# Setup of a hybrid layer kernel: small loads ahead of the casts, all of the first x tile at once

## Chip, cores, metric

One Trainium2 chip, one program on its 8 cores. Each core computes 2 of the 16 sequences and nothing is exchanged between cores. The metric is the time of one execution in microseconds of the slowest core; the value of a kernel is the median over its runs.

## What is computed

One decoder layer over x (16 sequences, 2048 tokens, width 1024) in float32. From the vector c come six modulation vectors; the first two scale and shift the normalised x. Then follow a mixer with two branches (attention in a window of 128 with a relative position bias, and a gated delta rule over chunks) and a gated MLP with a short convolution.

```
c_act = silu(c)
mod = c_act @ ada_w + ada_b
sh1, sc1, g1, sh2, sc2, g2 = split(mod, 6)
u = rms_norm(x, norm_mix_pre) * (1 + sc1) + sh1
h = x + g1 * rms_norm(hybrid_mixer(u), norm_mix_post)
u = rms_norm(h, norm_ffn_pre) * (1 + sc2) + sh2
out = h + g2 * rms_norm(conv_ffn(u), norm_ffn_post)
```

The inputs of the program are x, c, the weights, a bias table of 32 x 8, and small constants (identity, masks, a selection matrix).

## The kernel before

A core works through 8 tiles of 512 tokens (T), each of 4 blocks (b) of 128 tokens. The order of the work on every engine is written out by hand: a table gives each step (such as xA of tile 0, block 1) a time, and the steps of an engine are issued in the order of these times. `_add_setup` gives the steps of the setup and of tile 0's x their places, all ahead of the table's; `_add_transfers` does so for the loads. An engine executes its list in order, and a step begins with waits on semaphores.

Weights are float32 in HBM. They are cast to bfloat16 by the DMA itself, and such loads are issued by POOL (line 1866, `ld`). They go into a ring of 4 buffers (wr): a load waits until the unit four places back has been used. The order of the first units is kvg (528 KB as bfloat16), dq, q, dk, dv, z (1024 KB each), then ma0, ma1 and so on (768 KB). In tiles 0 and 1 or 2 all units are cast; a unit is then kept in HBM as bfloat16 and later loaded by SP without a cast.

The setup of a core, in the terms of the code:
- **SP** (lines 2100 to 2114) issues seven small loads: cst (256 KB, identity and masks), vec (130.5 KB), rowb and cact (8 KB each, in rows of 64 bytes), which count on the semaphore d_vec; lmask (448 KB), relb and selc (49.5 KB), which count on d_msk. Then two blocks of x (512 KB each, `xn_`, line 2084) into xnb0 and xnb1. It then waits for esb, writes it to HBM (escr, 12 KB), waits for that, and reads it back as Hk (1 MB, in rows of 1024 bytes, overlapping). After that it issues blocks 2 and 3 of x, which wait until PE has transposed blocks 0 and 1 out of the same two buffers, then four loads of xh (`xl`, line 2074), the copy of x for the residual sum, which is first used by `post` after the output projection of the tile. Then come blocks 0 and 1 of tile 1.
- **POOL** (lines 2052 to 2057) sets three constants and issues four casting loads of ada_w for mod vectors 0 and 1 (`ada_load`, line 1871, two of 1024 KB for each vector), then the casts of kvg, dq, q and dk. Then it takes part in the norm of x (`xA`, line 1937: the power -1/2 of the mean square, one small instruction for each block), then dv, the zeroing and preparing of the convolution's edge (`zh`, `cd`), the ada loads of vectors 2 and 3 (`adal`), z.
- **DVE, ACT, PE**: `e8` is first (line 1539, the cast of lmask to mk; line 922, selc times the bias table on PE, whose result esb SP writes out). Then `ada` 0 and 1: for each vector two groups of 8 matmuls (line 910), each followed by a copy to SBUF (line 1523) and 4 small transposes (line 915), at the end an addition (line 1526). `wc` (line 1534) makes the scale. ACT squares and sums a block of x as soon as it is there (`xA`, line 1259); DVE's `xA` (line 1564) stands behind `wc` in its list. `xB` scales a block (ACT line 1264 for even ones, DVE line 1569 for odd ones), `xT` transposes it on PE (line 945, in two halves of two blocks and four steps each) and ACT (line 1275) and DVE (line 1580) take turns in moving the result, scaled and shifted, into uT.
- Then k, v (line 984), the bias matmuls with Hk (line 928), the projections of dq, q, dk and dv with their convolution (line 963 on PE, 1339 and 1641 on ACT and DVE), z (line 1008) and the attention. A projection waits for all of uT. In ACT's list the square of tile 1's block 0 stands between the gates (`g`) and the first convolution piece.

Of the kernel before, what the change touches and what calls it, by code (L numbers as in the profile page):

```python
# [517 lines left out]
def _add_setup():  # L518
# [11 lines left out]
    for at in (pe, act, dve):  # L530
        for n, b in (("xA", range(4)), ("xB", range(4))):
            for i in b:
                if (n, 0, i) in at:
                    at[n, 0, i] = first + 2 + (3 if i > 1 else 0) + (1 if n == "xB" else 0) + 0.1 * i
        for hf in range(2):
            for k in range(4):
                if ("xT", 0, hf, k) in at:
                    at["xT", 0, hf, k] = first + 4 + 3 * hf + 0.1 * k
    for i in range(4):
        pool["xA", 0, i] = first + 2 + (3 if i > 1 else 0) + 0.1 * i  # L540
    for s in range(NSEQ):
# [29 lines left out]
def _add_transfers():  # L571
# [13 lines left out]
    for t in range(NTILES):  # L585
        for b in range(NB):
            if t:
                sp["xn", t, b] = AT["ACT"]["xA", t, b] - 12.0
            sp["xl", t, b] = po["po", "p2", t - 1, b] + 9.0 if t else -1e6 + 20
            sp["out", t, b] = po["po", "p2", t, b] + 3.0  # L590
# [26 lines left out]
def build_program():  # L617
# [24 lines left out]
    with contextlib.ExitStack() as st:  # L642
# [88 lines left out]
        PT = [v3(at_byte(rA, 8192 + 2048 * i, 1024, BF16), 8, 128) for i in range(2)]  # L731
        yat = at_byte(rA, 12288, 512, BF16)
        cvp = [v3(at_byte(rA, 4096 * i, 1024, F32), 2, T) for i in range(3)]
        sqb = [at_byte(rA, 12288 + 1024 * i, 512, BF16) for i in range(3)]
# [23 lines left out]
        def sem(name):  # L758
            return st.enter_context(nc.semaphore(name))

        def sig(name, *marks):
            return Sig(sem(name), list(marks))
# [4 lines left out]
        d_x = [sem(f"d_x{b}") for b in range(NB)]  # L767
        d_xn = [sem(f"d_xn{i}") for i in range(2)]
        d_o = [sem(f"d_o{b}") for b in range(NB)]
        d_w = [sem(f"d_w{i}") for i in range(NSLOT)]  # L770
# [113 lines left out]
        def _(pe):  # L884
# [53 lines left out]
            def xT(t, hf, k2):  # L938
# [4 lines left out]
                for kc in (2 * k2, 2 * k2 + 1):  # L943
                    for b in range(2):
                        i = pe.transpose(out=p[:, (kc % 2) * 256 + b * 128:(kc % 2) * 256 + b * 128 + 128], in_=xnb[b][:, kc * 128:(kc + 1) * 128], identity=ident)  # L945
                i.then_inc(*P_xt.up("t"))
# [285 lines left out]
        def _(act):  # L1232
# [19 lines left out]
            def xA(t, b):  # L1252
                w.wait_ge(d_xn[b % 2], 16 * (2 * t + b // 2 + 1))
                k = SQ_NO["xA", t, b]
                if k:
                    w.wait_ge(*A_sq.at("q", k - 1))
                if t:
                    w.wait_ge(*V_xv.at("v", 4 * (t - 1) + b))
                fn(out=jk, in_=xnb[b % 2][:, :], func=AF.Square, accum_out=pn_ss[:, NB + b:NB + b + 1]).then_inc(*A_sq.up("q"))

            def xB(t, b):
                if b % 2 == 0:
                    w.wait_ge(*G_xr.at("r", 4 * t + b))
                    fn(out=xnb[0][:, :], in_=xnb[0][:, :], func=AF.Copy, scale=pn_r[:, NB + b:NB + b + 1]).then_inc(*A_xb.up("x"))

# [239 lines left out]
        def _(dve):  # L1505
# [60 lines left out]
            def xB(t, b):  # L1566
                if b % 2:
                    w.wait_ge(*G_xr.at("r", 4 * t + b))
                    ts(out=xnb[1][:, :], in0=xnb[1][:, :], scalar1=pn_r[:, NB + b:NB + b + 1], scalar2=None, op0=ALU.mult).then_inc(*V_xb.up("x"))

# [283 lines left out]
        def _(pool):  # L1854
# [199 lines left out]
            pool.memset(ap=mone, constant=-1.0).then_inc(*G_set.up("c"))  # L2054
            w.wait_ge(*G_set.at("c"))
            ada_load(0)
            ada_load(1)
# [7 lines left out]
        def _(sp):  # L2065
# [5 lines left out]
            def xl(t, b):  # L2071
                if t:
                    w.wait_ge(d_o[b], 16 * t)
                sp.dma_start(out=xh[:, b, :], in_=xrow(x, t, b)).then_inc(d_x[b], 16)

# [4 lines left out]
            def xn_(t, b):  # L2080
                n = 2 * t + b // 2
                if n:
                    w.wait_ge(*P_xt.at("t", 4 * n - 1))
                sp.dma_start(out=xnb[b % 2][:, :], in_=xrow(x, t, b)).then_inc(d_xn[b % 2], 16)

# [13 lines left out]

            sp.dma_start(out=cst[:, :], in_=consts).then_inc(d_vec, 16)  # L2100
            sp.dma_start(out=vec[:, :], in_=vecs).then_inc(d_vec, 16)
            sp.dma_start(out=rowb[:, :], in_=bass.AP(rowc.tensor, 0, [[0, 128], [1, 16]])).then_inc(d_vec, 16)
            sp.dma_start(out=cact[:, :], in_=cT).then_inc(d_vec, 16)
            sp.dma_start(out=lm_st, in_=lmask).then_inc(d_msk, 16)
            sp.dma_start(out=raug[0:32, :], in_=relb).then_inc(d_msk, 16)
            sp.dma_start(out=selsb[0:33, :], in_=selc).then_inc(d_msk, 16)
            xn_(0, 0)
            xn_(0, 1)
            w.wait_ge(*V_set.at("esb"))
            sp.dma_start(out=escr, in_=Esb[0:8, :]).then_inc(d_esc, 16)  # L2110
            w.wait_ge(d_esc, 16)
            sp.dma_start(out=Hk, in_=bass.AP(escr.tensor, 0, [[1, 128], [NX, 8], [1, 256]])).then_inc(d_hk, 16)
            xn_(0, 2)
            xn_(0, 3)
            steps = {"ld": ld, "st": keep, "xl": xl, "xn": xn_, "out": out_}
# [77 lines left out]
```

## Time and profile before

| what | us |
|---|---|
| median of 3 runs (2567.69 to 2568.27) | 2567.74 |
| the profiled execution's own time | 2581.3 |
| its span, first to last instruction, slowest of 8 cores | 2579.8 |
| spans of the eight cores | 2538.7 to 2579.8 |

| engine | busy us, share of the span |
|---|---|
| PE (matmul) | 2242.0, 87% |
| DVE | 1624.8, 63% |
| ACT | 1435.0, 56% |
| POOL | 1280.3, 50% |

The page cuts the span into 40 slices of 64.5 us. In the first of them PE is busy two tenths of the time, in the second six, and from the fourth on eight or nine. All rows below are of core 2. Its times count from the first instruction of that core. A queue q0 is that of POOL's loads (the casts), q1 that of SP's. "idle before <-X" in brackets is the time in which an engine stood still before an instruction, and what ended it.

### The profile page before, as it was taken

How to read it: one execution, taken by the hardware profiler on the slowest of the kernel's cores; microseconds unless marked ns; L12 is line 12 of the kernel's file. 1: busy time of each engine (PE TensorE's matmuls, PEld its weight loads, DVE VectorE, ACT ScalarE, POOL GpSimd, SP SyncE). 2: the span in 40 equal slices, each digit the busy share in tenths (PEclk: the TensorE clock that was granted, in tenths of full speed). 3: DMA queues.
4: the chain of work that ended last, by engine and by line, in shares of the span. 5: the costliest groups of instructions: out<-in, count | busy, mean ns of one | idle time of the engine just before them, and what ended most of it. 6: DMA issues, size and time to landing. Idle time of an engine off the chain costs nothing.

```text
span 2579.8 us, 47811 instructions; the slowest of 8 cores (2538.7 to 2579.8 us)
## 1 busy us (share of the span) xinstructions
PE 2242.0 (87%) x13905; PEld 1205.9 (47%) x14138; DVE 1624.8 (63%) x3198; ACT 1435.0 (56%) x3216; POOL 1280.3 (50%) x1309
## 2 busy tenths in 40 slices
PE   2666887898879998999989998999899998997796
PEld 1334534454344554555455554555455544553342
DVE  1565557756487567865687557856687568853451
ACT  1443456744378445764578446755577447842461
POOL 0243245653476626663476436653576436663452
PEclk9877997999989998999989998999989998998787
DMA  9833573577947966475523442334523442334232
GB/s 176 167 56 67 117 140 72 93 140 195 214 94 166 207 200 171 124 196 164 176 100 127 143 167 97 140 110 154 187 83 119 153 168 93 115 114 161 94 112 76
DMA packets 60440, 351.26 MB, mean 136 GB/s; under 512 B 6899, under 2 KB 8092, under 8 KB 33308
## 3 DMA queue, kind: packets, MB, share of 16 engines
q1 hardware_dynamic: 46652, 257.69, 29.0%
q0 software_dynamic: 13536, 90.49, 20.9%
q8 instruction: 123, 2.02, 0.3%
q14 instruction: 129, 1.06, 0.1%
HBM read 390.39 MB, written 48.26 MB: 170 GB/s over the span
## 4 chain that ended last, share of the span: by engine, by line
PE 65%; DVE 13%; issue 9%; ACT 5%; DMA 4%; POOL 3%; DVEq 1%; ACTq 0%; SPq 0%; POOLq 0%
PE ps L963 31%; PE ps L1221 11%; PE ps L1198 3%; PE ps L1171 2%; PE ps L1185 2%; DVE ps L1680 2%; DVE rA L1676 2%; PE ps L1008 2%; DVE rA L1641 2%; DMA wr<-wts 1%; PE ps L953 1%; PE ps L1106 1%; PE ps L945 1%; PE ps L1120 1%; DMA rN<-selc 1%
## 5 line engine op out<-in xcount | busy, mean ns | idle before, releaser
L963 PE MATMUL ps<-uT,wr 128*128 128x512 bf16 x4785 | 1130.7, 385 | 36.3 <-DVE rA L1641 6.2
L963 PEld LDWEIGHTS ps<-uT,wr 128*128 128x128 bf16 x4928 | 472.6, 99 | 567.4 <-issue 108.5
L1221 PE MATMUL ps<-wr,rH 128*128 128x512 bf16 x1357 | 325.5, 386 | 3.7 <-DMA wr<-wts 0.5
L2050 POOL TENSOR_TENSOR rF<-rF 128x511 f32<-128x511 f32 x176 | 222.9, 1269 | 147.5 <-DVE rF L1840 123.4
L2042 POOL TENSOR_TENSOR rH<-rF 128x512 bf16<-128x512 f32 x176 | 223.5, 1271 | 128.4 <-ACT rF L1493 119.9
L1641 DVE SCALAR_TENSOR_TENSOR rA<-ps,vec,rA 128x509 f32<-128x509 f32 (+2 forms) x288 | 211.8, 746 | 68.2 <-ACT hdn L1340 48.1
L1221 PEld LDWEIGHTS ps<-wr,rH 128*128 128x128 bf16 x1408 | 135.7, 99 | 146.7 <-issue 29.5
L2035 POOL TENSOR_TENSOR xh<-xh,rH 128x512 f32<-128x512 f32 x128 | 166.1, 1318 | 35.1 <-DVE rH L1819 32.6
L1762 DVE TENSOR_TENSOR rN<-ps,mk 128x512 bf16<-128x512 f32 x192 | 130.0, 684 | 72.0 <-PE ps L1106 71.5
L1479 ACT ACTIVATE rF<-ps,vec 128x510 f32<-128x510 f32 x176 | 121.6, 691 | 78.0 <-POOL rH L2042 41.8
L1831 DVE SCALAR_TENSOR_TENSOR rF<-ps,vec,rF 128x510 f32<-128x510 f32 x176 | 130.9, 744 | 48.6 <-ACT hff L1480 48.1
L1838 DVE SCALAR_TENSOR_TENSOR rF<-ps,vec,rF 128x510 f32<-128x510 f32 x176 | 130.8, 743 | 46.1 <-ACT rF L1488 45.9
L1418 ACT ACTIVATE rN<-ps 128x512 bf16<-128x512 f32 x160 | 93.6, 601 | 112.3 <-PE ps L1116 112.3
L2022 POOL TENSOR_TENSOR rH<-rH 128x512 bf16<-128x512 f32 x64 | 73.8, 1154 | 163.5 <-DVE rH L1798 157.8
L1484 ACT ACTIVATE rF<-ps,vec 128x510 f32<-128x510 f32 x176 | 121.4, 690 | 52.0 <-PE ps L963 51.1
L1835 DVE SCALAR_TENSOR_TENSOR rF<-ps,vec,rF 128x511 f32<-128x511 f32 x176 | 131.9, 749 | 18.4
L1372 ACT ACTIVATE rA<-rA,nm 128x256 bf16<-128x256 f32 (+1 forms) x256 | 125.9, 497 | 25.3 <-DVE nm L1682 21.9
L1198 PE MATMUL ps<-wr,rH 128*128 128x512 bf16 x496 | 126.2, 409 | 12.5 <-POOL rH L2022 3.3
L2012 POOL TENSOR_TENSOR rN<-rN,half 128x4 f32<-128x4 f32 x32 | 32.8, 1025 | 197.4 <-DVE rN L1782 197.3
L1488 ACT ACTIVATE rF<-ps,vec 128x511 f32<-128x511 f32 x176 | 123.0, 699 | 6.9 <-POOL rF L2050 6.9
L1339 ACT ACTIVATE rA<-ps,vec 128x509 f32<-128x509 f32 x96 | 65.8, 686 | 106.1 <-PE ps L963 106.0
L2027 POOL TENSOR_TENSOR por<-por,half 128x1 f32<-128x1 f32 x64 | 36.8, 575 | 154.3 <-DVE por L1809 93.5
(219 smaller groups left out, 4158.9 us busy)
## 6 DMA issues: line engine op xcount, KB each, us to landing
wr<-wsc_up SPq DMA_DIRECT2D x61, 1024.0 KB, 5.1
wr<-wts POOLq DMA_DIRECT2D x54, 1024.0 KB, 13.2
wr<-wsc_dn SPq DMA_DIRECT2D x22, 1024.0 KB, 4.9
wr<-wts POOLq DMA_DIRECT2D x25, 768.0 KB, 10.7
wr<-wsc_ma SPq DMA_DIRECT2D x22, 768.0 KB, 5.2
wr<-wsc_md SPq DMA_DIRECT2D x22, 768.0 KB, 4.7
xnb<-x SPq DMA_DIRECT2D x32, 512.0 KB, 7.0
xh<-x SPq DMA_DIRECT2D x32, 512.0 KB, 6.6
```

The costliest lines, as they stand in the source:

```text
L963: i = mm(out=p, lhsT=wu[:, kc, c0:c0 + 128], rhs=uT[t % 2][:, kc, :], start=kc == 0, stop=kc == KC - 1)
L1198: i = mm(out=p[:, 512 * hf:512 * hf + 512], lhsT=m1[:, kc, blk(b)], rhs=wo_[:, kc, :], start=kc == 0, stop=kc == KC - 1)
L1221: i = mm(out=p, lhsT=hidT[:, fc, blk(b)], rhs=wd[:, f, :], start=fc == 0, stop=fc == NPAIR - 1)
L1372: i = fn(out=P[:, h, 0:nk], in_=sc[i_ % 2][:, e, 0:nk], func=AF.Exp, bias=nm[g % 2][:, h:h + 1], accum_out=den[g % 2][:, h:h + 1])
L1641: stt(out=acc[:, c % 2, sh:T], in0=p[:, 0:T - sh], scalar=vc(V_DNC, jt * 12 + c), in1=acc[:, c % 2, sh:T], op0=ALU.mult, op1=ALU.add).then ...
L1762: tt(out=S["Z"], in0=pb(f"y{l}"), in1=mk[:, l, :].unsqueeze(1).to_broadcast([128, 4, 128]), op=ALU.mult).then_inc(*VD.up(f"z{l}"))
L1831: stt(out=acc[:, 0, 2:T], in0=p[:, 0:T - 2], scalar=vc(V_FFC, pr), in1=acc[:, 0, 2:T], op0=ALU.mult, op1=ALU.add).then_inc(*V_up.up("g0"))
L1835: stt(out=acc[:, 0, 1:T], in0=p[:, 0:T - 1], scalar=vc(V_FFC, 44 + pr), in1=acc[:, 0, 1:T], op0=ALU.mult, op1=ALU.add).then_inc(*V_up.up(" ...
L1838: stt(out=acc[:, 1, 2:T], in0=p[:, 0:T - 2], scalar=vc(V_FFC, NPAIR + pr), in1=acc[:, 1, 2:T], op0=ALU.mult, op1=ALU.add).then_inc(*V_up.u ...
L2035: i = tt(out=xh[:, b, c0:c0 + 512], in0=xh[:, b, c0:c0 + 512], in1=yt[n % 2][:, c0:c0 + 512], op=ALU.add)
L2042: tt(out=hidT[:, pr, :], in0=ffp[pr % 3][:, 0, :], in1=ffp[pr % 3][:, 1, :], op=ALU.mult).then_inc(*G_hid.up("h"))
L2050: tt(out=acc, in0=acc, in1=fft[pr % 2][:, 1:T], op=ALU.add).then_inc(*G_up.up("v"))
```

## The change

The seven small loads are issued in another order. POOL waits for all seven before it issues its first load. Blocks 2 and 3 of tile 0's x get buffers of their own (xn0, in the region rA, which is otherwise used from the convolution on) and semaphores of their own, so all four blocks are loaded right behind the small loads, ahead of the round trip of esb. The order lists of tile 0's x change: all four xA, then all four xB, then all eight xT. The four loads of xh come behind blocks 0 and 1 of tile 1 in SP's list and wait for the last z projection of tile 0.

```diff
--- before.py
+++ after.py
@@ -531,13 +531,13 @@
-                    at[n, 0, i] = first + 2 + (3 if i > 1 else 0) + (1 if n == "xB" else 0) + 0.1 * i
+                    at[n, 0, i] = first + 2 + (1 if n == "xB" else 0) + 0.1 * i
 ...
-                    at["xT", 0, hf, k] = first + 4 + 3 * hf + 0.1 * k
+                    at["xT", 0, hf, k] = first + 4 + 0.5 * hf + 0.1 * k
 ...
-        pool["xA", 0, i] = first + 2 + (3 if i > 1 else 0) + 0.1 * i
+        pool["xA", 0, i] = first + 2 + 0.1 * i
@@ -586,7 +586,7 @@
-            sp["xl", t, b] = po["po", "p2", t - 1, b] + 9.0 if t else -1e6 + 20
+            sp["xl", t, b] = po["po", "p2", t - 1, b] + 9.0 if t else AT["ACT"]["xA", 1, 1] - 11.9
@@ -730,6 +730,7 @@
+        xn0 = [at_byte(rA, 4096 * i, D, F32) for i in range(2)]
@@ -758,6 +759,9 @@
         def sem(name):
 ...
+        def xnbuf(t, b):
+            return xn0[b - 2] if t == 0 and b > 1 else xnb[b % 2][:, :]
+
         def sig(name, *marks):
@@ -766,6 +770,7 @@
+        d_xn0 = [sem(f"d_xna{i}") for i in range(2)]
@@ -942,7 +947,7 @@
-                        i = pe.transpose(out=p[:, (kc % 2) * 256 + b * 128:(kc % 2) * 256 + b * 128 + 128], in_=xnb[b][:, kc * 128:(kc + 1) * 128], identity=ident)
+                        i = pe.transpose(out=p[:, (kc % 2) * 256 + b * 128:(kc % 2) * 256 + b * 128 + 128], in_=xnbuf(t, 2 * hf + b)[:, kc * 128:(kc + 1) * 128], identity=ident)
 ...
             def pnT(t, kc):
@@ -1250,18 +1255,21 @@
             def xA(t, b):
-                w.wait_ge(d_xn[b % 2], 16 * (2 * t + b // 2 + 1))
+                if t:
+                    w.wait_ge(d_xn[b % 2], 16 * (2 * t + b // 2))
+                else:
+                    w.wait_ge((d_xn if b < 2 else d_xn0)[b % 2], 16)
 ...
-                fn(out=jk, in_=xnb[b % 2][:, :], func=AF.Square, accum_out=pn_ss[:, NB + b:NB + b + 1]).then_inc(*A_sq.up("q"))
+                fn(out=jk, in_=xnbuf(t, b), func=AF.Square, accum_out=pn_ss[:, NB + b:NB + b + 1]).then_inc(*A_sq.up("q"))
 ...
             def xB(t, b):
                 if b % 2 == 0:
 ...
-                    fn(out=xnb[0][:, :], in_=xnb[0][:, :], func=AF.Copy, scale=pn_r[:, NB + b:NB + b + 1]).then_inc(*A_xb.up("x"))
+                    fn(out=xnbuf(t, b), in_=xnbuf(t, b), func=AF.Copy, scale=pn_r[:, NB + b:NB + b + 1]).then_inc(*A_xb.up("x"))
 ...
             def xT(t, hf, k2):
@@ -1566,7 +1574,7 @@
             def xB(t, b):
                 if b % 2:
 ...
-                    ts(out=xnb[1][:, :], in0=xnb[1][:, :], scalar1=pn_r[:, NB + b:NB + b + 1], scalar2=None, op0=ALU.mult).then_inc(*V_xb.up("x"))
+                    ts(out=xnbuf(t, b), in0=xnbuf(t, b), scalar1=pn_r[:, NB + b:NB + b + 1], scalar2=None, op0=ALU.mult).then_inc(*V_xb.up("x"))
 ...
             def xT(t, hf, k2):
@@ -2053,6 +2061,8 @@
             pool.memset(ap=mone, constant=-1.0).then_inc(*G_set.up("c"))
             w.wait_ge(*G_set.at("c"))
+            w.wait_ge(d_vec, 64)
+            w.wait_ge(d_msk, 48)
             ada_load(0)
             ada_load(1)
@@ -2071,6 +2081,8 @@
             def xl(t, b):
 ...
+                else:
+                    w.wait_ge(*P_z.at("z", 3))
                 sp.dma_start(out=xh[:, b, :], in_=xrow(x, t, b)).then_inc(d_x[b], 16)
 ...
             def out_(t, b):
@@ -2078,10 +2090,9 @@
                 sp.dma_start(out=xrow(out, t, b), in_=xh[:, b, :]).then_inc(d_o[b], 16)
 ...
             def xn_(t, b):
-                n = 2 * t + b // 2
-                if n:
-                    w.wait_ge(*P_xt.at("t", 4 * n - 1))
-                sp.dma_start(out=xnb[b % 2][:, :], in_=xrow(x, t, b)).then_inc(d_xn[b % 2], 16)
+                if t:
+                    w.wait_ge(*P_xt.at("t", 8 * t + 4 * (b // 2) - 1))
+                sp.dma_start(out=xnbuf(t, b), in_=xrow(x, t, b)).then_inc((d_xn0 if t == 0 and b > 1 else d_xn)[b % 2], 16)
 ...
             def ld(t, n):
@@ -2097,21 +2108,19 @@
                 sp.dma_start(out=wsc[n], in_=slot(t, n)[:, 0:UNIT_LEN[n]]).then_inc(d_st[UNIT_NO[t, n] % NSLOT], 16)
 ...
-            sp.dma_start(out=cst[:, :], in_=consts).then_inc(d_vec, 16)
-            sp.dma_start(out=vec[:, :], in_=vecs).then_inc(d_vec, 16)
+            sp.dma_start(out=cact[:, :], in_=cT).then_inc(d_vec, 16)
             sp.dma_start(out=rowb[:, :], in_=bass.AP(rowc.tensor, 0, [[0, 128], [1, 16]])).then_inc(d_vec, 16)
-            sp.dma_start(out=cact[:, :], in_=cT).then_inc(d_vec, 16)
-            sp.dma_start(out=lm_st, in_=lmask).then_inc(d_msk, 16)
             sp.dma_start(out=raug[0:32, :], in_=relb).then_inc(d_msk, 16)
             sp.dma_start(out=selsb[0:33, :], in_=selc).then_inc(d_msk, 16)
-            xn_(0, 0)
-            xn_(0, 1)
+            sp.dma_start(out=vec[:, :], in_=vecs).then_inc(d_vec, 16)
+            sp.dma_start(out=cst[:, :], in_=consts).then_inc(d_vec, 16)
+            sp.dma_start(out=lm_st, in_=lmask).then_inc(d_msk, 16)
+            for b in range(NB):
+                xn_(0, b)
             w.wait_ge(*V_set.at("esb"))
             sp.dma_start(out=escr, in_=Esb[0:8, :]).then_inc(d_esc, 16)
             w.wait_ge(d_esc, 16)
             sp.dma_start(out=Hk, in_=bass.AP(escr.tensor, 0, [[1, 128], [NX, 8], [1, 256]])).then_inc(d_hk, 16)
-            xn_(0, 2)
-            xn_(0, 3)
```

## Rows read from the trace of the kernel before

**Rows 1.** Spans of the cores, with the mean granted clock.

```profile
core 2: 2579.8 us, clock 0.925
```

**Rows 2.** Chain of waits, core 2, 0 to 200 us: start, length, what.

```profile
3.88 29.29 DMA rN<-selc
...
59.44 9.96 DMA xnb<-x
...
78.57 2.91 PE ps L963 x7
...
127.54 1.87 PE ps L1008 x4
```

**Rows 3.** Timeline, loads issued by POOL: start, length, engine, line.

```profile
1.87 1.30 POOL L1871 DMA_DIRECT2D rF<-ada_w  x2 [0.61 <-POOL half L2054]
...
3.16 1.07 POOL L1871 DMA_DIRECT2D rH<-ada_w  x2
...
83.98 0.58 POOL L1866 DMA_DIRECT2D wr<-wts  x1 [12.34 <-PE ps L984]
...
97.76 0.53 POOL L1866 DMA_DIRECT2D wr<-wts  x1 [7.85 <-PE ps L963]
```

**Rows 4.** DMA issues (last number: us from issue to landing): consts, fourth ada, first four units, Hk, z.

```profile
cst<-consts SPq DMA_DIRECT2D x1, 256.0 KB, 2.7
...
rH<-ada_w POOLq DMA_DIRECT2D x1, 1024.0 KB, 33.7
...
DMA to landing us min/median/max: 37.7/47.0/56.2
...
rN<-escr SPq DMA_DIRECT2D x1, 1024.0 KB, 19.2
...
wr<-wts POOLq DMA_DIRECT2D x1, 1024.0 KB, 29.5
```

**Rows 5.** Timeline of PE, ACT and DVE, core 2, 36 to 88 us.

```profile
36.98 3.41 PE L910 MATMUL ps<-rF,cactb 128*2 128x512 bf16 x8 [1.28 <-DVE cactb L1519]
...
39.64 1.06 ACT L1259 ACTIVATE jk<-xnb 128x1024 bf16<-128x1024 f32 x1 [16.05 <-DMA xnb<-x]
...
45.68 1.06 ACT L1259 ACTIVATE jk<-xnb 128x1024 bf16<-128x1024 f32 x1 [4.89 <-DMA xnb<-x]
...
48.48 1.89 PE L910 MATMUL ps<-rH,cactb 128*2 128x512 bf16 x8
...
52.07 0.25 DVE L1534 SCALAR_TENSOR_TENSOR wc<-mod,vec 128x8 f32<-128x8 f32 x2
...
54.62 2.79 PE L945 MATMUL ps<-cst,xnb 128*128 128x128 f32 x12 [2.94 <-DVE xnb L1569]
...
59.09 1.00 DVE L1580 TENSOR_SCALAR uT<-ps,wc,mod 128x256 bf16<-128x256 f32 x2 [1.35 <-PE ps L945]
...
77.05 0.99 DVE L1580 TENSOR_SCALAR uT<-ps,wc,mod 128x256 bf16<-128x256 f32 x2 [1.35 <-PE ps L945]
...
86.40 1.06 ACT L1259 ACTIVATE jk<-xnb 128x1024 bf16<-128x1024 f32 x1
```

**Rows 6.** DMA queues (packets, MB, share) in 5:40 twice, 40:50; then stretches.

```profile
q0 software_dynamic: 734, 4.91, 84.5%
q1 hardware_dynamic: 691, 1.46, 14.8%
...
q0 software_dynamic: 226, 1.64, 98.2%
...
55.00:60.00 5.00, 3.50 (x16) 2.73 (x14) 1.91 (x4) 2.04 (x4) 0.00 (x0) 0.50 0.91 173
...
65.00:70.00 5.00, 0.00 (x0) 0.00 (x0) 0.15 (x1) 1.61 (x3) 0.55 (x1) 0.50 0.99 346
...
75.00:80.00 5.00, 3.37 (x12) 2.27 (x14) 1.69 (x4) 1.02 (x2) 0.00 (x0) 0.50 0.18 38
...
140.00:150.00 10.00, 7.39 (x43) 3.20 (x43) 5.21 (x15) 6.79 (x16) 5.06 (x2) 0.53 0.00 0
```

The stretches in rows 6 give busy us and number of instructions for PE, PEld, DVE, ACT and POOL, then the granted clock of PE, the share of the DMA engines and GB/s.

## The prediction

> **What bounds the kernel now.** I read the spans of the cores first, then the waits chain and the timeline of the first 110 us, and last the DMA work by stretch. The slowest core spans 2579.8 us [rows 1]; the profiled execution reads 2581.3 us, 13.6 above the 2567.7 median of the runs. In the chain [rows 2] the reader is to see two waits in which nothing is computed. The small load selc ends the first: it is issued at 3.88 and lands at 33.2. The second is the third and fourth block of x, from 59.44 to 69.4. The first projection starts only at 78.57. After that the chain is compute on PE, DVE and ACT; I found one more wait of an engine for a DMA, the last link shown being PE's start on z at 127.54, about when that matrix lands (97.76 + 29.5 = 127.3) [rows 3, 4]. So what matters is when uT is complete, U = 78.04 (77.05 + 0.99, [rows 5]), and whether everything behind follows it.
>
> Why the small load is slow: POOL starts its casting loads at 1.87 [rows 3], and these fill the DMA engines. From 5 to 40 us the cast queue has 84.5% of the engines' time while SP's queue moves 1.46 MB in 691 packets; alone, casts move 1.64 MB in 10 us, 164 GB/s [rows 6]. SP's packets take turns with the casts' at nearly one to one (691 to 734), so 256 packets of 64 bytes (rowb, cact) cost as many turns as two blocks of x. Two blocks that follow each other land 6.1 us apart (39.64, 45.68) [rows 5].
>
> **The change, part by part.** (a) *Start of the casts.* The seven small loads go in another order but stay seven issues, the last at 3.88 [rows 2]; a load that is alone lands in 2.7 us [rows 4]. With the bytes of the seven (0.93 MB at the 346 GB/s that plain loads reach [rows 6] is 2.7 us, mostly under the issues) POOL's two new waits end at about 7.2; bounds 6.6 and 10. That is 5.3 later than 1.87. Behind the waits on POOL stand four ada loads, four weight loads, then the rsqrt steps of x, which are not due before 48.
>
> The Trainium skill (DMA: Bandwidth & Descriptors, "Anatomy of one DMA") fits a load as about 2.0 us plus its bytes at 436 GB/s, which would end the waits at 3.88 + 2.0 + 2.1 = 8.0 and the whole sum 0.8 us later; for the lone load it gives 2.6, and the trace agrees with 2.7.
>
> (b) *Last quarter of ada.* Before, it is issued at 3.7 (second of the pair at 3.16) and lands 33.7 us later, at 37.4 [rows 3, 4]: 35.5 after the first issue. Most of SP's 1.46 MB were moved beside it [rows 6]. After, it moves about as much: of four blocks of x (2.1 MB, issued from about 4.4 at 0.5 us each) roughly 0.8 MB have landed when the first cast bytes flow at 9.3, 1.3 MB are left, and part of Hk. So 7.2 + 35.5 = 42.7. Casts alone would need 4.19 MB / 164 = 25.6 us, so 7.2 + 2 + 25.6 = 34.8 is the floor; with waits that end at 10 and all of Hk (1.05 MB, 3.0 us at 346 GB/s) on top of the measured case it is 48.5. I take 42.7, the measured case.
>
> By the Trainium skill (DMA: Bandwidth & Descriptors, "Queues, rings and completion order") an engine serves its queues in turn, a packet at a time. Equal turns in time would halve the casts while 1.3 MB of x drain, and cost some 4 us more; the row has the casts at 84.5% beside SP's packets, so I do not add it.
>
> (c) *Vector wc.* Before, all four quarters had landed when PE began at 36.98, so 15.3 us of steps ran back to back. After, each quarter (about 7 us apart) is worked off as it lands, and only the last stands behind 42.7: from its first matmul, 48.48, to wc, 52.31, it took 3.8 us [rows 5]. Those eight matmuls took 1.89 us; the first eight, after an idle PE, 3.41. The granted clock was 0.50 (1.2 GHz) in 55 to 60, right behind a stretch in which PE had mostly stood idle since 50.4 [rows 5, 6], and PE would idle some 3 us between quarters: I take the slow level, 3.8 + 1.5 = 5.3. wc at 48.0 instead of 52.3.
>
> (d) *x to uT.* From wc to the first transpose 2.3 us. The first half took 54.62 to 60.09, 5.5; the second has the same steps, so 5.5 of the 17.95 us from there to 78.04 are its own. The 12.5 us between them go, since all four blocks are squared long before 48: even at 6.1 us each under casts, 1.3 MB are in by 26. Back to back with 1.0 overlapped: 2.3 + 5.5 + 5.5 - 1.0 = 12.3, so U = 60.3, 17.7 earlier. ACT and DVE scale one more block ahead of their first eviction (1.1 and 0.75 us), mostly beside POOL's four rsqrt steps; the evictions of the first half lie beside the transposes of the second, and of that overlap, about 2, I count only 1.0 and leave the rest for these.
>
> (e) *escr and Hk.* The esb copy is ready near 11, SP's escr write stands behind x in the same queue, about 26, then Hk took 19.2 us [rows 4], so 46 to 50; its matmul comes 5 us after U, at 65. Cost nothing; if it came after 65, each us would count in full.
>
> (f) *The next casts.* dk landed 56.2 after its issue (5.8, the last of four), at 62.0, then the cast queue stood idle until dv at 83.98 [rows 3, 4]: DMA share 0.18 in 75 to 80 [rows 6]. After: 7.2 + 60.1 = 67.3 for dk, dv issued at 66.3, so the idle stretch is what pays for the late start. z: casts up to it are 14.2 MB, 86.4 us at 164, plus about 2.7 MB of plain traffic at 346, 7.8 us, from 9.2: 103.4 without any gap, while compute asks for it at 127.5 - 17.7 = 109.8. No wait, but only 6 us of room: a gain beyond 24 cannot pass this point.
>
> (g) *Tile 1's x.* SP issues it behind the last transpose, 1.0 before U. ACT wants block 0 in program order at U + 8.4 (86.40), ahead of its first conv piece. The engines were idle then (0.18 [rows 6]); now dk and dv casts run, so between 6.1 + 2 and 10 (the third block beside dk, 59.44 to 69.4 [rows 2]). Room 9.4. I charge 0.7.
>
> (h) *xh.* Four loads leave their old place behind the third and fourth block of x and wait for the last z projection, about 131. The engines' share is 0.00 from 140 to 150 [rows 6], in the new time 122 to 132, and xh is first touched by the output projection of tile 0, a hundred us on. Cost nothing; the SP queue behind it next holds tile 1's third block, due near 190. With that cover gone 2.1 MB would cost 6 us.
>
> Sum: -17.7 + 0.7 = -17.0. Against the profiled execution 2581.3 - 17.0 = 2564.3; against the median **2550.7 us**, 0.7% faster. (A measurement of this kernel tells about 0.2%, 5 us, from no change.)
>
> **The rivals.** *Casts come early* (0.12): the last quarter near 36 to 38, clock up. Then wc is at 41 and U at 53; z binds, gain 22 to 24: 2544. For it: the floor of (b). Against: Hk and x share that stretch.
> *Casts come late* (0.14): quarter at 48, slow clock, U 65.6, and xn waited for 2 to 4 us: gain 8 to 10, 2559. For it: plain packets cost turns. Against: 35.5 already contains such traffic.
> *The gain is lost later* (0.04): the fixed order lists meet other arrival times and engines wait elsewhere for what an order puts first, until the 17 us are used up; 2563 to 2570. Against: no DMA wait but z, DMA share 0.00 at 140 to 150.
> *Slower by ACT's place in line* (0.03): tile 1's block 0 is served as slowly as the first block before (issued at 6.6 behind selc, landed 39.6, 33 us). It would land at 59.3 + 33 = 92 against 68.7 wanted; ACT, and the conv and k evictions behind it, stop for 23.6: 17.7 - 23.6 = 6 us slower, 2574. It decides from a landing over 27 us after issue. Against: those 33 us were spent behind 64-byte packets and lmask, which now lie before the casts; 6.1 us is what a block itself costs.
> By the Trainium skill (TensorE: Matmul & The Clock Gate, "What's actually happening") the array's default is half rate and only activity lifts it; the first eight matmuls and the 0.50 after a sparse stretch agree. Were it 1.0 throughout, 1.5 us less, still the main case.
> That the change doesn't do what it says is no real case: the casts can't start before the semaphores.
>
> **How the numbers follow.** Main case 0.67, 2550.7, own range 2546 to 2555. The range leaves out 0.04 + 0.03 and the far tails of the first two rivals, takes in their centres and with them the bounds of (b): 2543 to 2561. Faster: 0.67 + 0.12 + 0.12 (of the late case) = 0.91. Same: 0.03 of the lost gain and 0.02 of the late case, 0.05. Slower: 0.03, and 0.01 for a gain more than lost, 0.04.
>
> **What would show it.** The two waits gone from the chain; first cast issue at 6.6 to 10; last ada quarter at 41 to 45 with matmul groups of about 3.4 us spaced by 7; the first k projection near 61; dv issued at about 66; no DMA wait of ACT over 2 us at tile 1's first square; z projections near 110; xh at about 131. Wrong if the last ada quarter lands after 50, if an xn or z wait of over 5 us stands at the 68 to 125 stretch, or if the spacing from the first projection to the end is not the old 2501 us (2579.8 - 78.6) within 4.

## The result, and the profile after

The changed kernel takes 2557.47 us (median of 15 runs) against 2569.93 for the kernel before in the same measurement; run beside run the ratio is **0.9961, 95% interval 0.9947 to 0.9975**. The ratio leaves out the executions in which the cores of one die ran at a lower clock and took 7 to 11% longer (five of the fifteen before, one after), which the medians hold. Of 2567.74 us that is 10.0 us gained, between 6.4 and 13.6. Faster, as forecast, and inside the range of 2543 to 2561, but with 10 of the 17 us: about 2557.7, outside the 2546 to 2555 that the prediction gave its main case. The profiled execution of after reads 2563.25 us, 18.1 less than the 2581.3 of the one before.

First the spans, with each core's mean granted clock. They lie 28 us apart, so that one core against another says little; means over the eight cores are used below where a few us matter.

```profile
core 2: 2538.3 us, clock 0.937
...
core 6: 2561.7 us, clock 0.935
```

The chain of waits of core 6, from 0 to 130 us (start, length, what):

```profile
3.75 5.78 DMA rN<-lmask
...
12.80 9.43 DMA escr<-rN
22.29 46.69 DMA rN<-escr
69.12 5.73 PE ps L933 x8
74.85 10.37 PE ps L968 x48
```

Both waits of [rows 2], selc and the second half of x, are gone. In their place stands one load that the prediction had priced at nothing: `rN<-escr`, Hk, the table that the bias is made from. The timeline of core 6, 0 to 120 us:

```profile
10.13 1.30 POOL L1879 DMA_DIRECT2D rF<-ada_w  x2 [8.88 <-DMA rN<-lmask]
...
12.80 0.29 SPq L2121 DMA_DIRECT2D escr<-rN  x1
...
22.29 0.38 SPq L2123 DMA_DIRECT2D rN<-escr  x1
...
24.10 3.57 PE L915 MATMUL ps<-rF,cactb 128*2 128x512 bf16 x8 [12.03 <-DMA rF<-ada_w]
...
30.33 3.57 PE L915 MATMUL ps<-rF,cactb 128*2 128x512 bf16 x8 [1.17 <-DMA rF<-ada_w]
...
44.06 3.57 PE L915 MATMUL ps<-rH,cactb 128*2 128x512 bf16 x8 [1.74 <-DMA rH<-ada_w]
...
49.52 0.24 DVE L1542 SCALAR_TENSOR_TENSOR wc<-mod,vec 128x8 f32<-128x8 f32 x2
...
59.21 1.02 SPq L2095 DMA_DIRECT2D xnb<-x  x2
59.25 1.00 DVE L1588 TENSOR_SCALAR uT<-ps,wc,mod 128x256 bf16<-128x256 f32 x2 [0.86 <-PE ps L950]
...
60.39 1.89 PE L968 MATMUL ps<-uT,wr 128*128 128x512 bf16 x8 [1.25 <-DVE uT L1588]
...
64.78 0.58 POOL L1874 DMA_DIRECT2D wr<-wts  x1 [12.45 <-PE ps L989]
...
69.12 5.73 PE L933 MATMUL ps<-rN,cst 128*128 128x512 f32 x8 [4.95 <-DMA rN<-escr]
...
75.52 1.06 ACT L1267 ACTIVATE jk<-xnb 128x1024 bf16<-128x1024 f32 x1 [8.31 <-DMA xnb<-x]
...
77.03 0.68 ACT L1347 ACTIVATE rA<-ps,vec 128x509 f32<-128x509 f32 x1 [0.35 <-issue]
```

Read it against the prediction's steps. The casts start at 10.13, the last ada quarter is worked on from 44.06, wc follows at 49.52, and uT is complete at 59.25 + 1.00 = **60.25**, where 60.3 was forecast and 78.04 was before [rows 5]. Up to here all of the gain is there. Then PE stands still for 4.95 us until Hk has landed at 69.0, its eight bias matmuls take 5.73 us, and ACT waits 8.31 us for the first block of tile 1's x, which stands behind Hk in SP's queue. Core 6 has the longest span, but in these two waits it is one of the mild ones: over the eight cores PE waits 4.6 to 14.2 us for Hk (mean 8.3) and ACT 5.9 to 18.5 for that block (mean 12.1). The same on core 6 among the waits between 60 and 640 us (total, times, longest):

```profile
ACT jk L1267 <- DMA xnb<-x: 15.5, 2, 8.3
...
PE ps L933 <- DMA rN<-escr: 4.9, 1, 4.9
```

The DMA queues in 30 to 40 us (packets, MB, share of the engines' time), and the issue of Hk with its time to landing:

```profile
q0 software_dynamic: 195, 1.47, 85.9%
q1 hardware_dynamic: 197, 0.20, 13.0%
...
rN<-escr SPq DMA_DIRECT2D x1, 1024.0 KB, 46.7
```

195 cast packets against 197 of Hk's, one for one, although a cast packet carries 7.5 KB here and one of Hk's 1 KB. Hk reads 8 rows of 256 floats for each of 128 partitions: 1024 packets. At 197 in 10 us they need 52 us; it took 46.7 (48.5 as the mean over the cores). In the kernel before Hk took 19.2 [rows 4], and its issue stands there at 46.98, with the casts running out until 62. The queues of the kernel before, core 2, in 53 to 57 us and then in 57 to 63:

```profile
q0 software_dynamic: 83, 0.61, 80.8%
q1 hardware_dynamic: 110, 0.11, 18.4%
...
q1 hardware_dynamic: 785, 0.88, 71.5%
q0 software_dynamic: 39, 0.21, 19.9%
```

The row of 19.2 us was thus one of a load that moved most of its packets in the last few us, when hardly any cast packets were left to take turns with. By the Trainium skill (DMA: Bandwidth & Descriptors, "Queues, rings and completion order") an engine takes its queues in turn at the granularity of packets; the 195 to 197 agree.

### The profile page after: what moved, and what is told of

The parts are those of the page before. It is cut to its first block, busy times and chain, and to the rows that moved or that the text cites. A ratio compares the mean times of both kernels' runs of the same rounds, so it can differ in the third digit from the quotient of the medians.

```text
span 2561.7 us, 48045 instructions; the slowest of 8 cores (2533.5 to 2561.7 us)
## 1 busy us (share of the span) xinstructions
PE 2248.4 (88%) x14138; PEld 1203.9 (47%) x14138; DVE 1627.0 (64%) x3198; ACT 1434.4 (56%) x3216; POOL 1280.7 (50%) x1309
## 4 chain that ended last, share of the span: by engine, by line
PE 67%; DVE 11%; issue 7%; DMA 7%; ACT 4%; POOL 3%; DVEq 0%; ACTq 0%; SPq 0%; POOLq 0%
PE ps L968 33%; PE ps L1226 11%; PE ps L1203 3%; PE ps L1176 2%; DMA wr<-wts 2%; DMA rN<-escr 2%; DVE ps L1688 2%; DMA wsc_md<-wr 2%; DVE rA L1684 2%; PE ps L1190 2%; PE ps L1111 2%; PE ps L1125 2%; PE ps L1013 1%; PE ps L1121 1%; PE ps L1087 1%
## 6 DMA issues: line engine op xcount, KB each, us to landing
wr<-wts POOLq DMA_DIRECT2D x54, 1024.0 KB, 12.3
wr<-wts POOLq DMA_DIRECT2D x25, 768.0 KB, 11.3
```

## The experiments

Means over the eight cores of the profiled executions, in us. U is when uT is complete; the others are times at which something starts: "bias" the first bias matmul, "conv" ACT's first conv piece, "z" ACT's last z activation of tile 0. The last two columns are against the kernel before.

```
kernel            U     bias   conv   z      z less before   ratio (95%)
before            77.2  82.4   88.2   152.6
changed           59.7  71.9   80.4   141.3  -11.3           0.9961 (0.9947-0.9975)
e_after           59.4  70.9   79.1   140.3  -12.3           0.9960 (0.9937-0.9983)
e_hkrow           61.0  65.6   71.5   135.0  -17.6           0.9943 (0.9922-0.9965)
e_hkact           59.8  73.4   81.2   142.9   -9.7           0.9949 (0.9924-0.9974)
e_zfirst          59.5  68.7   76.5   140.6  -12.0           0.9958 (0.9942-0.9973)
e_smallonly       79.7  85.0   90.8   154.6   +2.0           1.0009 (0.9993-1.0025)
e_nowait          72.0  76.2   82.0   145.1   -7.5           0.9972 (0.9956-0.9988)
e_early_z         60.5  65.8   73.0   136.6  -16.0           0.9948 (0.9935-0.9962)
e_nowait_early_z  78.2  82.1   87.7   152.0   -0.6           1.0003 (0.9990-1.0016)
e_wide            64.1  68.8   74.9   139.1  -13.5           0.9964 (0.9948-0.9980)
e_wide_z          65.4  69.3   75.3   139.2  -13.4           0.9952 (0.9938-0.9967)
e_wide_z_lm       64.3  69.3   75.1   140.1  -12.5           0.9959 (0.9937-0.9980)
e_xhold           59.6  69.6   107.5  169.7  +17.2           1.0087 (1.0053-1.0122)
```

**e_hkrow: the same bytes in 128 rows.** Hk's load reads one row of 8 KB for each partition in place of eight of 1 KB. It takes other places of the table, so the bias of this kernel is another one; bytes, waits and steps are the same.

```diff
-sp.dma_start(out=Hk, in_=bass.AP(escr.tensor, 0, [[1, 128], [NX, 8], [1, 256]])).then_inc(d_hk, 16)
+sp.dma_start(out=Hk, in_=bass.AP(escr.tensor, 0, [[1, 128], [1, 2048]])).then_inc(d_hk, 16)
```

> The changed kernel with one edit: Hk is read back with one row of 8192 bytes for each partition instead of eight rows of 1024 bytes (same bytes, 128 packets in place of 1024; the bias is then read from other places of the table, so the computation of the bias is changed). Theory (packets take turns with the casts, about 22 in a us, so that 1024 of them cost 47 us): Hk lands about 6 to 8 us after its issue, near 30 instead of 69; PE's wait of 4.9 us ahead of the bias matmuls goes, the tile 1 block of x, which stands behind Hk in SP's queue, lands by 68 instead of 73 to 76, and ACT's first conv piece begins near 71 instead of 77. From there up to 6 us earlier, but z then lands no earlier than about 107 and takes part of it back: total 2 to 6 us faster than the changed kernel. Rival (bytes, not packets, set Hk's time beside the casts): Hk still lands after 60 and nothing moves.

Its slowest core, core 1, the issue with its landing and then the timeline:

```profile
rN<-escr SPq DMA_DIRECT2D x1, 1024.0 KB, 14.2
```

```profile
67.18 3.65 PE L933 MATMUL ps<-rN,cst 128*128 128x512 f32 x8
...
70.38 1.06 ACT L1267 ACTIVATE jk<-xnb 128x1024 bf16<-128x1024 f32 x1
...
73.01 0.69 ACT L1347 ACTIVATE rA<-ps,vec 128x509 f32<-128x509 f32 x1 [1.48 <-PE ps L968]
...
111.22 6.29 PE L1013 MATMUL ps<-wr,uT 128*128 128x512 bf16 x16 [3.88 <-DMA wr<-wts]
```

14.2 us where 46.7 were; no bracket stands behind the bias matmuls or ACT's square, so neither waits, and the eight matmuls take 3.65 us instead of 5.73. The first conv piece comes 16.7 us before that of the kernel before, where the changed one has 7.8. On four of the other cores ACT's square still waits, for 0.6 to 2.5 us. So the number of packets, and not the bytes, held both waits. Then z's DMA binds for 3.88 us on this core and for 1.4 to 6.5 on six of the eight; on the changed kernel no core waits there, but in the kernel before they did too (step (f) below). The ratio, 14.6 us of gain with an interval of 9 to 20, holds the 17 of the sum.

**e_hkact: escr and Hk by ACT's queue**, right behind ACT's first steps; x of tile 1 then has SP's queue to itself.

```diff
+w.wait_ge(*V_set.at("esb"))
+act.dma_start(out=escr, in_=Esb[0:8, :]).then_inc(d_esc, 16)
+w.wait_ge(d_esc, 16)
+act.dma_start(out=Hk, in_=bass.AP(escr.tensor, 0, [[1, 128], [NX, 8], [1, 256]])).then_inc(d_hk, 16)
```

> The changed kernel, but escr and Hk are issued on ACT's DMA queue, so that neither stands behind the four blocks of x, and tile 1's x not behind Hk. Theory of packets: escr lands near 15 instead of 22, Hk 47 us later, at 62, ahead of its use at 65.5, and tile 1's first block lands near 67; the first conv piece on ACT near 71 instead of 77; total 2 to 5 us faster than the changed kernel. While x and Hk both drain, three queues take turns and the casts get less: the last ada quarter may land up to 2 us later, which is lost in full. Rival (the cost is the number of packets in the engines, whichever queue): Hk lands at 69 as before and the wait stays.

```profile
rN<-escr ACTq DMA_DIRECT2D x1, 1024.0 KB, 55.1
```

```profile
75.97 5.66 PE L933 MATMUL ps<-rN,cst 128*128 128x512 f32 x8 [12.06 <-DMA rN<-escr]
```

Issued at 20.76, 1.5 us earlier than on core 6 of the changed kernel, Hk lands 55.1 us later and PE waits 12 us for it (core 7; issue and timeline). A landing at 62 and a gain of 2 to 5 us were expected; the wait stays, as the rival there has it. Another queue doesn't lessen the turns, and escr's write of 12 KB holds ACT for 11 us. At z this kernel is 1.6 us behind the changed one; its ratio can't be told from that one's. ACT's wait for tile 1's x was still 5.85 us, so that wait is only in part one for the place behind Hk.

**e_zfirst: z's load issued ahead of the ada loads of vectors 2 and 3**, to see whether z's landing costs anything in the changed kernel.

```diff
     AT["SP"] = sp
+    pool["adal", 2] = pool["ld", 0, "z"] + 0.01
+    pool["adal", 3] = pool["ld", 0, "z"] + 0.02
```

> The changed kernel with z cast ahead of the ada loads 2 and 3 on POOL. Theory (z's landing at 110.1 binds the start of the z projections at 111.4, at least in part): z lands near 93, the first z projection runs before 111 if PE has it next, gain 0 to 2 us against the changed kernel; the ada loads land near 120, ahead of 144, where PE needs them. Rival (the conv chain on DVE ends last there, z is covered): no change within 1 us in the shift after 120. A loss of several us if the ada loads come after 144.

```profile
84.75 0.57 POOL L1876 DMA_DIRECT2D wr<-wts  x1 [17.33 <-PE ps L970]
85.31 1.07 POOL L1881 DMA_DIRECT2D rF<-ada_w  x2
...
87.41 2.08 POOL L1961 TENSOR_TENSOR rA<-dqk 128x512 bf16<-128x512 bf16 x2
...
114.19 3.61 PE L1015 MATMUL ps<-wr,uT 128*128 128x512 bf16 x16 [0.31 <-DVE rA L1651]
```

z lands 8.5 us after its issue instead of 24.3, and PE's start on z is still set by DVE's conv steps (core 2). z at -12.0 against -11.3 and the ratio show no gain. But the move isn't free, so it doesn't test z's load alone. z's load waits for its buffer, and the four ada loads behind it now take 2.1 us of POOL's time before its next step on the q and k pieces (L1961), which in the changed kernel follows z's load directly; PE waits for that step 2.7 us (0.6 on core 6 of the changed kernel). From ACT's first conv piece to its last it is 36.7 us as the mean over the cores, where the changed kernel has 33.3. All kernels here with z's new place have 36.5 to 37.6, and all with the old one 33.3 to 34.7.

**e_after: the changed kernel once more**, on the chip of the first experiments.

> The changed kernel itself on the same chip as the others: ratio to the kernel before 0.995 to 0.997; U (uT complete) near 60.3, Hk landing at 69, first conv piece on ACT at 77, z projections from 111.4.

0.9960. How late Hk is varies: on core 4 of this execution the bias matmuls start at 74.38 and ACT waits 17.13 us for tile 1's x, while on core 7 it waits 2.31. U varies by less (59.4 against 59.7).

**The change in two parts.** e_smallonly is the kernel before with only the new order of the small loads and POOL's waits; e_nowait is the changed kernel without these waits.

```diff
             w.wait_ge(*G_set.at("c"))
-            w.wait_ge(d_vec, 64)
-            w.wait_ge(d_msk, 48)
             ada_load(0)
```

> The kernel before with only the first part: new order of the small loads and POOL's two waits; x in two pairs and xh in their old places. Theory (the parts need each other): wc near 48 to 49, but blocks 2 and 3 of x stand behind Hk in SP's queue, whose 1024 packets take 47 us from about 15, so they land near 68 and 74 and U is 80 to 83, against 77 to 78 before: 2 to 6 us slower than the kernel before. Rival (the early small loads alone bring the gain): U near 73, 4 us faster than before.

> The changed kernel without POOL's two waits (new order of the small loads, all four x blocks at once, xh late): the casts start at 1.9 again. Theory (ahead of the casts' first bytes at about 4 the 64-byte packets are already through, and each 128 packets behind them cost 6 us beside the casts): lmask lands near 12 to 15, the four blocks of x at about 18, 24, 30 and 36, the last ada quarter near 38; wc near 43 and U near 55 instead of 60; Hk is issued near 40 and lands near 66 to 70, so PE waits at the bias matmuls for 6 to 10 us and most of the earlier U is given back: the same as the changed kernel within 3 us at the first conv piece (77 to 80). Rival (the small loads are held up for 30 us as before): U at 66 or later, total slower than the changed kernel by 3 to 8 us.

e_nowait on core 2, timeline, with the time to landing of Hk being 8.1 us:

```profile
32.11 0.63 DVE L1547 CAST mk<-rN 128x896 bf16<-128x896 f32 x1 [32.11 <-DMA rN<-lmask]
...
61.80 1.06 ACT L1267 ACTIVATE jk<-rA 128x1024 bf16<-128x1024 f32 x1 [7.28 <-DMA rA<-x]
63.01 0.38 SPq L2121 DMA_DIRECT2D rN<-escr  x1
...
75.80 3.65 PE L933 MATMUL ps<-rN,cst 128*128 128x512 f32 x8
```

Neither half brings the whole. With the waits alone, U is at 79.7, since the third and fourth block of x now stand behind Hk, which takes 46.7 to 48.6 us: no difference from the kernel before that can be measured. With the four blocks at once but the casts first, x drips in beside them (the last block at 61.8), U is at 72.0, and Hk, issued when the casts are over, takes 8.1 us: 0.9972. Its interval overlaps that of the changed kernel, so what POOL's waits add shows at z (3.8 us), not in the ratio. Together the two halves give U = 59.7, and pay with Hk.

**Hk earlier.** e_early_z issues the two tiny loads that Hk is made from first, lets ACT's queue carry escr and Hk before the casts begin, and has z's new place too; e_nowait_early_z drops POOL's waits from it.

```diff
+            sp.dma_start(out=raug[0:32, :], in_=relb).then_inc(d_rel, 16)
+            sp.dma_start(out=selsb[0:33, :], in_=selc).then_inc(d_rel, 16)
             sp.dma_start(out=cact[:, :], in_=cT).then_inc(d_vec, 16)
...
+                w.wait_ge(*V_set.at("esb"))
+                act.dma_start(out=escr, in_=Esb[0:8, :]).then_inc(d_esc, 16)
+                w.wait_ge(d_esc, 16)
+                act.dma_start(out=Hk, in_=bass.AP(escr.tensor, 0, [[1, 128], [NX, 8], [1, 256]])).then_inc(d_hk, 16)
```

> The changed kernel with the bias table's small loads first on a semaphore of their own, its matmul ahead of the mask's cast, escr and Hk issued on ACT's DMA queue, and z cast ahead of ada 2 and 3. Theory of packets: esb is ready near 7, Hk issued near 9.5, ahead of the casts' first bytes at 12, and lands by 15 to 40 in any case ahead of 60; PE's wait ahead of the bias goes, tile 1's block lands by 68, ACT's first conv piece at 71 to 72 as with the one-row Hk; z no longer waits. Cores' mean span 6 to 10 us under the changed kernel's. Rival (what the one-row Hk gained came from the changed bias data): first conv piece at 71 but no gain in the total.

> As the one before and without POOL's two waits: casts from 1.9. Theory: the bias table's two loads land by 8 even beside the casts (they are issued first), Hk is issued near 14 and takes turns with x and casts, landing near 61 to 65; the last ada quarter lands near 40, U near 56; the bias matmul asks for Hk at 61, so it waits up to 4 us. Total between 0 and 4 us under that of the variant with the waits. Rival (three queues in turn slow the casts by as much as the early start brings): U at 60, no gain or a loss of up to 4 us.

```profile
5.71 0.52 ACTq L1246 DMA_DIRECT2D escr<-rN  x1
...
13.26 0.40 ACTq L1248 DMA_DIRECT2D rN<-escr  x1
...
65.66 3.67 PE L936 MATMUL ps<-rN,cst 128*128 128x512 f32 x8 [1.26 <-DMA rN<-escr]
```

escr's 12 KB take 7.5 us even while no cast runs (core 5), so Hk starts only at 13.26, takes 52.3 us and lands just in time. U is kept (60.5) and z comes 16.0 us earlier: 0.9948, the lowest ratio with the right bias beside e_hkact's 0.9949, though both intervals overlap that of the changed kernel. Part of what early Hk brings goes back through z's new place, as in e_zfirst. Without POOL's waits a gain of up to 4 us more was expected, and the contrary came: Hk's packets stand between all the others from 13.8 on (core 1), lmask lands at 39.1, the last block of tile 0's x only at 68.7, U is at 78.2, and nothing of the gain is left.

**Hk in 128 rows with the right bias.** e_wide reads per partition one row over all eight heads (7 NX + 256 floats, 11.5 KB) and lets the matmul pick its 256 of each; e_wide_z has z's new place too, and e_wide_z_lm moves lmask behind x, out of POOL's wait, and its cast on DVE behind wc.

```diff
-            sp.dma_start(out=Hk, in_=bass.AP(escr.tensor, 0, [[1, 128], [NX, 8], [1, 256]])).then_inc(d_hk, 16)
+            sp.dma_start(out=Hkf[:, 0:7 * NX + 256], in_=bass.AP(escr.tensor, 0, [[1, 128], [1, 7 * NX + 256]])).then_inc(d_hk, 16)
```

> The changed kernel with Hk read back as one row of 11776 bytes for each partition, all eight heads with the gaps between them (128 packets, 1.5 MB, the right bias; the tile keeps the stride of 384). Theory of packets: as with the one-row Hk: it lands 14 to 18 us after its issue, near 38, PE does not wait for it, first conv piece on ACT at 71 to 72, cores' mean span 3 to 8 us under the changed kernel's; the larger Hk (0.5 MB more beside the casts) costs up to 1 us at U. Rival (the one-row variant gained through its data): first conv piece early but the total as the changed kernel's.

> As the one before with z cast ahead of ada 2 and 3. Theory: with the conv pieces 6 us earlier z's landing is what PE waits for (3.9 us in the one-row variant), and this takes that wait away: 2 to 4 us under the one before; ratio to the kernel before 0.992 to 0.994. Rival (DVE's conv chain ends last there): the same as the one before.

> As the one before, with lmask (448 KB) issued behind x and no longer in POOL's wait, its cast to mk on DVE behind wc. Theory (every us by which the casts start later is lost at wc): casts start near 8.5 instead of 10.2, wc and U 1 to 2 us earlier, the same in the total. Rival (x then lies more in the casts' time and takes back what the start gives): U within 0.5 us.

e_wide, core 6, the issue, the waits and the timeline:

```profile
rN<-escr SPq DMA_DIRECT2D x1, 1472.0 KB, 17.7
```

```profile
PE ps L916 <- DMA rH<-ada_w: 8.9, 2, 8.2
```

```profile
51.97 0.24 DVE L1543 SCALAR_TENSOR_TENSOR wc<-mod,vec 128x8 f32<-128x8 f32 x2
...
66.92 3.65 PE L934 MATMUL ps<-rN,cst 128*128 128x512 f32 x8
```

Hk is there 25 us before it is wanted. But now it takes its bytes from the casts in the very stretch in which ada is awaited: PE waits 8.2 us for a quarter where in the changed kernel it waited under 2 us for each of the last three, and U moves from 59.7 to 64.1; up to 1 us was expected. SP's queue (packets, MB, share) from the start of the casts to the landing of the last quarter, in the changed kernel (10 to 44 us) and in e_wide (10 to 48), both core 6:

```profile
q1 hardware_dynamic: 880, 2.09, 24.0%
...
q1 hardware_dynamic: 613, 3.15, 31.7%
```

Fewer packets, but 1.1 MB more, since only about 0.4 MB of the changed kernel's slow Hk fall into this stretch: SP's packets hold the engines for 12.0 us (0.317 x 38) where they held them for 8.2. In e_hkrow about 0.6 MB more moved there, and U moved by 1.3. At the 346 GB/s of plain loads [rows 6] the two amounts would be 3.1 and 1.7 us, against 4.4 and 1.3 measured. So **packets set how long such a load takes itself, bytes set, roughly, what the others pay for it**. The ratios of the three, 0.9964, 0.9952 and 0.9959, can't be told from that of the changed kernel. For e_wide_z 0.992 to 0.994 was expected: z's new place takes away PE's wait for z's matrix (3.3 us in e_wide) and gives as much back in the conv pieces, as in e_zfirst, so z starts at 139.2 instead of 139.1. The earlier start of the casts in e_wide_z_lm (8.1 instead of 10) gives 1.1 us of U and nothing behind it.

**e_xhold: the copy of x for the residual in its old place**, right behind Hk and ahead of tile 1's x.

```diff
-            sp["xl", t, b] = ... if t else AT["ACT"]["xA", 1, 1] - 11.9
+            sp["xl", t, b] = ... if t else -1e6 + 20
...
-                else:
-                    w.wait_ge(*P_z.at("z", 3))
```

> The changed kernel with the four xh loads back in their old place, behind Hk and ahead of tile 1's x. Theory (packets in one queue follow each other at about 6 us a block beside casts): xh stands behind Hk, lands near 75 to 93, and tile 1's first block behind it near 95 to 100 instead of 73 to 76; ACT waits for it in program order and the first conv piece slips from 77 to near 97 to 101: 12 to 20 us slower than the changed kernel, and z's early landing doesn't help. Rival (xh's place is free, as the forecast had it): no change.

```profile
xh<-x SPq DMA_DIRECT2D x4, 512.0 KB, 61.2
```

```profile
107.29 1.06 ACT L1267 ACTIVATE jk<-xnb 128x1024 bf16<-128x1024 f32 x1 [38.11 <-DMA xnb<-x]
```

ACT waits 38 us for tile 1's first block (core 6) and stops the conv pieces behind it: 17 us later than the kernel before at z, 22 us slower by the ratio. The residual copy's move, which the prediction booked as free, carries the gain: with the other parts alone the kernel is slower than before.

## Why the prediction was right, and where it was not

The rivals "casts early" and "casts late" are out by U = 60.25. "ACT's place in line" did not decide, but it was near: tile 1's x landed 16.1 us after its issue on core 6 and 13.7 to 26.3 over the eight cores, where it would decide from 27 and 8 to 10 were reckoned with. The sign and the mechanism up to uT held; what failed lies behind it. That the time still fell into the range is luck in part: the 10 us are those of the "casts late" case (8 to 10), which did not happen, and of a cost that the sum had at nothing.

(a) Missed by 3 us: POOL's waits ended at 10.1, not 7.2; 10.1 is at the upper bound. lmask took 5.78 us after its issue at 3.75 (chain of after), more than twice the 2.7 of a lone load [rows 4]. Probably x, issued right behind it, shares the engines; e_wide_z_lm, with lmask behind x, has 8.1. The 8.0 that the prediction worked out from the Trainium skill (DMA: Bandwidth & Descriptors, "Anatomy of one DMA") was early too; the page gives that fit for loads issued by POOL, and these are SP's.

(b) The quarter was worked on at 44.06 with 42.7 as forecast: late by the 3 us of (a), early by 1.6 in the span itself (33.9 us from the first cast, not 35.5). The floor and the top weren't reached.

(c) Right: groups of 3.57 us, spaced 6 to 7, the slow level. wc at 49.8 was 1.8 late, with (b).

(d) The span from wc to uT was 10.5 us instead of 12.3, as more of ACT's and DVE's work overlapped than was counted. U = 60.3 came out to a tenth because (a) and (d) cancel; its two parts were each off by 2 to 3 us.

(e) **The step that failed.** "Then Hk took 19.2 us [rows 4], so 46 to 50", and "Cost nothing". That duration was taken from a row in which the load moved most of its packets while the casts ran out (785 against 39 in 57 to 63), and carried to a stretch in which it is beside them for its whole length. The prediction itself had read the rule, nearly one packet of SP's per packet of POOL's [rows 6], and had counted it for rowb and cact, but not for Hk's 1024 rows; with 20 turns per us it gives about 50 us and, from an issue at 22.3, a landing at 72. Measured: 46.7, at 69.0; over the eight cores 39.3 to 52.7, mean 48.5. The condition that the step named, "if it came after 65, each us would count in full", was met. The price: conv starts 20.7 us after U (80.4 - 59.7), in e_hkrow 10.5, before 11.0.

(g) The same queue again. 0.7 us was charged for tile 1's x and ACT waited 8.3 (5.9 to 18.5 over the cores), as its blocks were issued before Hk had landed and stand behind it in SP's queue. The xn wait of over 5 us that was named as a sign of error stands in the trace. With Hk in time, in e_hkrow, the longest is 2.5 us.

(f) z was there at 110.1 (85.75 + 24.3), where 103.4 at the earliest was forecast, and asked for at 111.4; no wait, but less room than thought. The 109.8 of the step was no time at which compute asks: it was 127.5 - 17.7, and 127.5 is when z's matrix had landed. The kernel before already waited for it, here core 1 of it with ACT's last conv piece ahead, and then core 6 of the changed kernel:

```profile
124.52 0.69 ACT L1339 ACTIVATE rA<-ps,vec 128x509 f32<-128x509 f32 x1 [1.79 <-PE ps L963]
...
128.93 5.99 PE L1008 MATMUL ps<-wr,uT 128*128 128x512 bf16 x16 [4.48 <-DMA wr<-wts]
```

```profile
111.44 3.61 PE L1013 MATMUL ps<-wr,uT 128*128 128x512 bf16 x16 [0.31 <-DVE rA L1649]
```

As the mean over the cores PE starts on z 3.2 us behind the start of ACT's last conv piece in the kernel before, and 0.3 in the changed one. Once Hk is in time, z's DMA binds again (3.8 us in e_hkrow).

(h) Its cost was nothing, as forecast, at 136.6 (mean) instead of 131. Its worth was missed: e_xhold.

What was lost of the 17.5 us of U: 9.7 by the first conv piece (20.7 - 11.0), of which 3.5 come back by the last z activation (81.6 us after U, before 75.4: 6.2 lost), so that 11.3 are left, and the ratio has 10.0. Of the 9.7 about 7 belong to Hk, since the bias matmuls start 12.2 us after U instead of 5.2; the rest is their slow pace (5.73 against 3.65 us) and the wait for tile 1's x. The part regained is in the main z's load: 2.9 of the 3.5 us are the wait of (f), which the kernel before had and the changed one, as late as it comes to z, has not; the conv pieces are 1.2 us shorter and the steps from PE's start on z 0.6 longer. So the rival "the gain is lost later" has happened for about 40% of the gain, by one named load and not by the order lists. The spacing from the first projection to the end, meant to show it, shows nothing on single cores (2501.3 on core 6 and 2477.6 on core 2), but as means over the eight it is 2482.2 before and 2488.5 after: 6.3 us more, what was lost at z.

## What to carry to other kernels

Before a duration is taken over from a row, ask what ran beside the load in that row, and what will after the change; beside casting loads a plain load costs its packets times the turn, so count its rows first. A load that is made of many short rows is no free rider in a queue: either it goes ahead of the casts, or in few long rows, and then its bytes must be kept out of the stretch in which something else is awaited. Moving a load also moves the time that issuing it takes on the engine, and what stands behind it there. When a wait is removed, look at the next thing that the same queues must deliver, and keep out of that queue whatever isn't due.

## What the runs showed of the hardware

- SP's packets and the casts' take turns one for one while both have work, at several sizes: 195 cast packets of 7.5 KB against 197 of 1 KB, and in e_nowait 524 against 524 in 20 to 45 us, where SP's are mostly rows of x (3.3 KB in the mean). 1 MB takes 46.7 us in 1024 rows and 14.2 in 128.
- A third queue does not make it faster: 51 to 56 us for Hk on ACT's queue (e_hkact), beside SP's and POOL's, against 39 to 53 on SP's.
- The write of 12 KB to escr takes 9.4 us behind x (12.80 to 22.2), and still 7.5 when issued at 5.7 with x in flight but no casts running.
- PE that has idled runs its next matmuls at the slow pace: the eight bias matmuls take 5.73 us after an idle 4.95 (granted clock 0.64 in 69 to 75), 5.66 after 12.06, but 3.67 after an idle 1.26 (e_early_z), and 3.65 where nothing was waited for.
- Issuing two casting loads takes POOL about 1.1 us, in which its other steps stand still (L1881 in e_zfirst).
